# Hybrid decoder layer on eight cores: the last three output blocks in halves of 256 tokens, an earlier convolution load, a later norm product, and wider spacing of weight casts

**Trace summary.** One profiled execution on the slowest core, in us unless ns is written; L12 is line 12 of the kernel. 1 busy time (PEld: TensorE's weight loads), 2 busy tenths in 40 slices (PEclk: granted clock), 3 DMA queues, 4 the chain that ended last, 5 costly groups with the idle time before them and its releaser, 6 DMA issues.

```text
span 2504.0 us, 54270 instructions; the slowest of 8 cores (2477.0 to 2504.0 us)
## 1 busy us (share of the span) xinstructions
PE 2278.2 (91%) x19692; PEld 1060.9 (42%) x19692; DVE 1076.3 (43%) x1713; ACT 1654.5 (66%) x1905; POOL 513.8 (21%) x731
## 2 busy tenths in 40 slices
PE   4887879898998979999999999999999999999996
PEld 1343434444444434444444444444444444444442
DVE  3545435535444453433425424333442542453553
ACT  2156567878888677777778767777777777741311
POOL 0133222222222301113013013101301310311401
PEclk9898989999999989999999999999999999999998
DMA  6857747676766856545545654564574465354453
GB/s 158 194 121 172 170 131 178 160 183 138 182 155 171 183 140 156 174 114 147 194 136 132 186 163 109 142 224 105 153 213 117 127 190 165 100 166 152 137 175 103
DMA packets 220369, 389.01 MB, mean 155 GB/s; under 512 B 25168, under 2 KB 143440, under 8 KB 217936
## 3 DMA queue, kind: packets, MB, share of 16 engines
q1 hardware_dynamic: 179200, 267.44, 38.0%
q0 software_dynamic: 40912, 118.10, 19.7%
HBM read 354.64 MB, written 72.81 MB: 171 GB/s over the span
## 4 chain that ended last, share of the span: by engine, by line
PE 63%; ACT 10%; DMA 7%; SPq 6%; issue 6%; DVE 5%; POOL 2%; ACTq 0%; DVEq 0%; POOLq 0%
PE pbig L301 55%; PE pbig L660 8%; ACT s_pt L815 5%; SPq L1582 2%; DMA s_qo<-q_s 2%; DMA s_xs<-xT 2%; POOL s_ssA L1383 1%; DMA s_cv<-conv_s 1%; SPq L1579 1%; DMA s_at<-attn_s 1%; ACT L850 1%; DVE s_hT L1180 1%; DVE s_x L1208 1%; DVE s_tmp L1204 1%; ACT s_rstd L850 1%
## 5 line engine op out<-in xcount | busy, mean ns | idle before, releaser
L815 ACT ACTIVATE s_pt<-pbig,s_btab 128x1024 bf16<-128x1024 f32 x1024 | 1090.6, 1110 | 293.4 <-PE pbig L660 292.4
L301 PE MATMUL pbig<-s_h,s_wr 128*128 128x512 bf16 x2816 | 651.8, 380 | 1.6 <-DVE s_sa L1228 1.0
L660 PE MATMUL pbig<-s_qo,s_kr 64*128 64x512 bf16 x2048 | 330.4, 386 | 96.5 <-ACT s_pt L815 63.0
L301 PEld LDWEIGHTS pbig<-s_vr,s_pt 128*128 128x128 bf16 x8832 | 310.1, 98 | 208.8 <-issue 207.8
L301 PE MATMUL pbig<-s_vr,s_pt 128*128 128x65 bf16 x8832 | 374.2, 195 | 10.3 <-POOL s_pt L1364 9.9
L301 PEld LDWEIGHTS pbig<-s_h,s_wr 128*128 128x128 bf16 x2816 | 261.4, 98 | 286.1 <-issue 8.3
L1228 DVE SCALAR_TENSOR_TENSOR s_sa<-s_th,pbig 128x512 f32<-128x512 f32 x176 | 120.9, 687 | 358.1 <-ACT s_th L975 357.7
L301 PE MATMUL pbig<-s_actA,s_wr 128*128 128x512 bf16 x1024 | 246.0, 382 | 0.0
L1383 POOL TENSOR_TENSOR s_ssA<-s_ssA,s_sqr 128x512 f32<-128x512 f32 x98 | 133.1, 1358 | 498.5 <-ACT s_sqr L947 377.6
L660 PEld LDWEIGHTS pbig<-s_qo,s_kr 64*128 64x128 bf16 x2048 | 74.6, 94 | 341.5 <-issue 340.3
L975 ACT ACTIVATE s_th<-pbig 128x512 f32<-128x512 f32 x176 | 105.0, 597 | 147.3 <-PE pbig L301 146.6
(11 more groups left out here) (151 smaller groups left out, 2191.1 us busy)
## 6 DMA issues: line engine op xcount, KB each, us to landing
s_wr<-wg_b SPq DMA_DIRECT2D x88, 512.0 KB, 5.3
s_wr<-wu_b SPq DMA_DIRECT2D x88, 512.0 KB, 6.4
s_wr<-wd_b SPq DMA_DIRECT2D x128, 352.0 KB, 3.8
s_vr<-v_s SPq DMA_DIRECT2D x224, 130.0 KB, 7.1
s_kr<-k_s SPq DMA_DIRECT2D x224, 128.0 KB
s_xs<-xT POOLq DMA_DIRECT2D x48, 512.0 KB, 7.7
s_u<-u_s POOLq DMA_DIRECT2D x32, 540.0 KB, 9.3
s_x<-xT POOLq DMA_DIRECT2D x32, 512.0 KB, 8.6
```

Source lines behind the costliest of these rows:

```text
L301: return tensor.matmul(out, lhsT=lhsT, rhs=rhs, start=start, stop=stop, **kw)
L660: ins = tensor.matmul(pb[b], lhsT=kring[un % NKV][r:r + 64, k0:k0 + 128], rhs=qo[hn % NQ][r:r + 64, :], start=True, stop=True)
L815: scalar.activation(out=pt[g % NPT][:, 1024 * half:1024 * half + 1024], in_=pflat[:, 1024 * half:1024 * half + 1024], func=AF.Exp, bias=bt ...
```

**Starting point.**

- median of 3 runs: 2507.79 us (2502.84 to 2510.28)
- profiled execution: 2505.57 us
- its span, slowest core: 2504.0 us (cores 2477.0 to 2504.0)
- granted TensorE clock by core: 0.964 to 0.972 of full
- PE busy: 2278.2 us, 91% of the span
- ACT, DVE, POOL busy: 66%, 43%, 21%
- chain that ended last: PE 63%, ACT 10%, DMA 7%, SP queue 6%, DVE 5%
- PE busy in the last of 40 slices: 6 tenths

**Computes.**

```python
def rmsnorm(x, g):
    return x * lax.rsqrt(jnp.mean(x * x, axis=-1, keepdims=True) + EPS) * g
...
    h = rmsnorm(x, g_mix_pre[l])
    proj = h @ w_in[l]
    a_val, a_gate, q, k, v, f_logit = jnp.split(proj, splits, axis=-1)
    u = causal_depthwise_conv(a_val * jax.nn.sigmoid(a_gate), conv_w[l], conv_b[l])
    conv_out = jax.nn.silu(layernorm(u, conv_ln_g[l], conv_ln_b[l]))
    log_f = jax.nn.log_sigmoid(f_logit + b_forget[l])
    attn = forgetting_attention(heads(q), heads(k), heads(v), log_f.transpose(0, 2, 1))
    mix = jnp.concatenate([conv_out, attn_out], axis=-1) @ w_out[l]
    x = x + rmsnorm(mix, g_mix_post[l])
    h = rmsnorm(x, g_ffn_pre[l])
    y = (jax.nn.silu(h @ w_gate[l]) * (h @ w_up[l])) @ w_down[l]
    x = x + rmsnorm(y, g_ffn_post[l])
```

**Change tried.** The output blocks 5 to 7 of the last chunk are computed for tokens 0 to 255 and then for tokens 256 to 511, and the closing norm, its residual add and its stores follow for each half. The squares of these blocks go as tiles of their own into the product with ones, instead of being added on VectorE. ScalarE issues a logarithm on a spare tile earlier. GpSimd's two rows of the closing step move to VectorE. The load of the convolution tile is placed after FFN group 3 instead of 5 (for chunks 1 to 7). In the last chunk the norm product of chunk 6 is placed after group 2 instead of 0. The casts are spaced by 12.8 modelled microseconds instead of 10.5.

```diff
-                T["f_load", 0] = clock[0]
+                T["cv_load", 0] = T["f_load", 0] = clock[0]
...
+        def last_down():
+
+            for t in range(2):
+                for ob in range(5, 8):
+                    b = bank("d", LAST, ob, t)
+                    for f in range(NFB):
+                        use = 38 * LAST + 22 + 2 * ob + f // 11
+                        W = wr[use % NWR]
+                        if t == 0 and f % 11 == 0:
+                            pe.wait_ge(d_wr[use % NWR], 16 * (use // NWR + 1))
+                        ins = mm(pb[b][:, 0:256], W[:, f % 11 * 128:f % 11 * 128 + 128], act_tile(f)[:, 256 * t:256 * t + 256], f == 0, f == NFB - 1)
+                    ins.then_inc(pe_d, 2)
+                    T["dh", ob, t] = clock[0]
+                    freed[b] = (a_Y, 8 * LAST + 3 * t + ob + 1)
+                    yield NFB * 0.11
+                    if t == 1 and ob == 5:
+                        yield from last_stats(0)
+            yield from last_stats(1)
+
+        def last_stats(t):
+            b = bank("n", 3, LAST, t)
+            pe.wait_ge(v_fin, 2)
+            out = pb[b][:, 0:256]
+            for k in range(2):
+                mm(out, ones_bf[:], hlA[:, k, 256 * t:256 * t + 256], k == 0, False)
+            for k in range(3):
+                pe.wait_ge(a_Y, 8 * LAST + 3 * t + 6 + k)
+                ins = mm(out, ones_bf[:], sq[:, 3 * t + k, 0:256], False, k == 2)
+            ins.then_inc(pe_n, 1)
+            T["n", 3, LAST, t] = clock[0]
+            freed[b] = (a_ln, NCH + len(norms) + t)
+            yield 5 * 0.11
...
                     yield from up(j, fg)
-                    if fg == 0 and j > 0:
+                    if fg == (2 if j == LAST else 0) and j > 0:
                         yield from stats(3, j - 1)
                     if j == 0 and fg == 0:
                         T["u4go", LAST] = clock[0]
@@ -626,18 +659,20 @@
                     if j == 0 and fg == 3:
                         yield from conv_stats(LAST)
                     if j < LAST:
+                        if fg == 3:
+                            T["cv_load", j + 1] = clock[0]
                         if fg == 5:
                             yield ("need", j + 1)
                             T["f_load", j + 1] = clock[0]
                         elif 6 <= fg <= 9:
                             yield from out_proj(j + 1, (2 * fg - 12, 2 * fg - 11))
-                for ob in range(8):
+                for ob in range(8 if j < LAST else 5):
                     if j < LAST and ob == 0:
                         yield from stats(1, j + 1)
                     if j < LAST and ob == 5:
                         yield from stats(2, j + 1)
                     yield from down(j, ob)
-            yield from stats(3, LAST)
+            yield from last_down()
...
+            yield T["d", LAST, 0, 1] + 3.0
+            act.wait_ge(g_cs, NOWN)
+            scalar.activation(out=c1[:, 0:1], in_=epsb[:, 0:1], func=AF.Ln)
+            for t in range(2):
+                half = rstd[:, 256 * t:256 * t + 256]
+                m = NCH + len(norms) + t
+                yield T["n", 3, LAST, t] + 0.3
+                act.wait_ge(v_r, 8 * (NCH + len(norms) - 1))
+                act.wait_ge(pe_n, len(norms) + t)
+                scalar.activation(out=half, in_=pb[bank_of["n", 3, LAST, t]][:, 0:256], func=AF.Ln, bias=epsb[:, 0:1], scale=1.0 / D).then_inc(a_ln, 1)
+                act.wait_ge(a_ln, m)
+                scalar.activation(out=half, in_=half, func=AF.Exp, scale=-0.5).then_inc(a_r, 1)
...
+            act.wait_ge(pe_cl, 2 * NOWN)
+            for t in range(2):
+                for ob in range(5, 8):
+                    yield T["dh", ob, t] + 0.3
+                    act.wait_ge(pe_d, 16 * LAST + 2 * (3 * t + ob) + 2)
+                    act.wait_ge(v_y, 8 * LAST + 3 * t + ob + 1)
+                    scalar.activation(out=sq[:, 3 * t + ob - 5, 0:256], in_=pb[bank_of["d", LAST, ob, t]][:, 0:256], func=AF.Square).then_inc(a_Y, 1)
...
-                if which == 3 and j == LAST:
-                    for n, k in enumerate(range(6)):
-                        yield t0 + 1.7 * n
-                        dve.wait_ge(a_r, NCH + m)
-                        c = chained(vector.tensor_tensor(out=tmp[n % 2][:], in0=mix[:, k, :], in1=rstd[:], op=ALU.mult))
-                        dve.wait_ge(v_own, c)
-                        vector.tensor_tensor(out=X[:, k, :], in0=tmp[n % 2][:], in1=X[:, k, :], op=ALU.add).then_inc(v_r, 1)
                     continue
...
+            for t in range(2):
+                for n in range(4):
+                    yield T["n", 3, LAST, t] + 2.4 + 1.4 * n
+                    dve.wait_ge(a_r, NCH + len(norms) + t)
+                    dve.wait_ge(v_y, 8 * LAST + 8 + 3 * t)
+                    rows = lambda a: a[:, 2 * n:2 * n + 2, 256 * t:256 * t + 256]
+                    y = tmp[n % 2][:].rearrange("p (a t) -> p a t", a=2)
+                    c = chained(vector.tensor_tensor(out=y, in0=rows(mix), in1=rstd[:, 256 * t:256 * t + 256].unsqueeze(1).to_broadcast([128, 2, 256]),
+                                                     op=ALU.mult))
+                    dve.wait_ge(v_own, c)
+                    vector.tensor_tensor(out=rows(x1[LAST % 2]), in0=y, in1=rows(x1[LAST % 2]), op=ALU.add).then_inc(v_r, 1)
...
-        def last_sum():
-            for k in range(5, 8):
-                yield T["d", LAST, k, 1] + 2.1
-                dve.wait_ge(a_Y, 8 * LAST + k + 1)
-                if k == 5:
-                    dve.wait_ge(g_Y, 9 * LAST + 4)
-                else:
-                    dve.wait_ge(v_fin, k - 5)
-                vector.tensor_tensor(out=ssV[:], in0=ssV[:], in1=sqr[1][:], op=ALU.add).then_inc(v_fin, 1)
-            dve.wait_ge(v_fin, 3)
+            for t in range(2):
+                for ob in range(5, 8):
+                    yield T["dh", ob, t] + 0.35
+                    dve.wait_ge(pe_d, 16 * LAST + 2 * (3 * t + ob) + 2)
+                    vector.tensor_scalar(out=mix[:, ob, 256 * t:256 * t + 256], in0=pb[bank_of["d", LAST, ob, t]][:, 0:256],
+                                         scalar1=V(V_GFPOST + ob), scalar2=None, op0=ALU.mult).then_inc(v_y, 1)
+
+        def last_split():
+
+            yield T["d", LAST, 4, 1] + 4.5
+            dve.wait_ge(g_Y, 9 * LAST + 4)
             dve.wait_ge(pe_n, stat_no(3, LAST - 1))
             vector.tensor_copy(out=hlA[:, 0, :], in_=ssV[:]).then_inc(v_fin, 1)
-            dve.wait_ge(v_fin, 4)
+            dve.wait_ge(v_fin, 1)
             vector.tensor_tensor(out=hlA[:, 1, :], in0=ssV[:], in1=hlA[:, 0, :], op=ALU.subtract).then_inc(v_fin, 1)
...
-        def last_rows():
-            m = NCH + stat_no(3, LAST)
-            X = x1[LAST % 2]
-            for n, k in enumerate((6, 7)):
-                yield T["n", 3, LAST] + 2.4 + 3 * n
-                pool.wait_ge(a_r, m)
-                c = chained(gpsimd.tensor_tensor(out=sqr[n][:], in0=mix[:, k, :], in1=rstd[:], op=ALU.mult))
-                pool.wait_ge(g_own, c)
-                gpsimd.tensor_tensor(out=X[:, k, :], in0=sqr[n][:], in1=X[:, k, :], op=ALU.add).then_inc(g_out, 1)
...
-                yield 140.0 + 10.5 * n
+                yield 140.0 + 12.8 * n
...
-                yield T["f_load", j] + 0.2
+                yield T["cv_load", j] + 0.2
...
-            for n, k in enumerate((0, 1, 2, 6, 3, 4, 7, 5)):
-                yield T["n", 3, j] + 10.0 + n
-                if k < 6:
-                    sp.wait_ge(v_r, r_before(m) + k + 1)
-                else:
-                    sp.wait_ge(g_out, k - 5)
-                sync.dma_start(out=yT_d[j, :, k:k + 1, :], in_=X[:, k:k + 1, :]).then_inc(d_y[j % 2][k // 2], 16)
+            for t in range(2):
+                for g in range(4):
+                    yield T["n", 3, LAST, t] + 4.0 + 1.4 * g
+                    sp.wait_ge(v_r, r_before(m) + 4 * t + g + 1)
+                    sync.dma_start(out=yT_d[j, :, 2 * g:2 * g + 2, 256 * t:256 * t + 256],
+                                   in_=X[:, 2 * g:2 * g + 2, 256 * t:256 * t + 256]).then_inc(d_y[j % 2][g], 16)
 
         start = [max(T["c3", j], T["q", j, 3], T["k", 2 * j + 1, 3]) + 12.0 for j in range(NOWN)]
         unit_end = [steps_before(j, h) + 2 * u + 1 for j in range(NOWN) for h in range(NH) for u in range(j + 1)]
```

More of the change, by code:

```diff
@@ L266, in build_program @@
                                 "sa", "act", "y"))
-    g_set, g_w4, g_own, g_cs, g_F, g_csq, g_sel, g_A, g_Y, g_out = (sem("g_" + n) for n in ("set", "w4", "own", "cs", "F", "csq", "sel", "A", "Y", "out"))
+    g_set, g_w4, g_own, g_cs, g_F, g_csq, g_sel, g_A, g_Y = (sem("g_" + n) for n in ("set", "w4", "own", "cs", "F", "csq", "sel", "A", "Y"))
     v_fin, v_suf, v_raw, v_off, v_at = (sem("v_" + n) for n in ("fin", "suf", "raw", "off", "at"))
@@ L280, in build_program @@
     T, bank_of = {}, {}
```

(47 more changed lines are left out.)

**After the run.** New time over old: 0.9929, so faster.

| | before | after |
|---|---|---|
| median of 18 runs each | 2526.38 us | 2497.96 us |
| ratio after to before | | 0.9929, interval 0.9906 to 0.9953 |
| profiled execution | 2505.57 us | 2512.03 us |
| its spans by core | 2477.0 to 2504.0 us | 2461.4 to 2510.4 us |
| mean of its eight spans | 2493.2 us | 2480.2 us |

On the 2507.79 us known before the forecast the ratio stands for 17.8 us (11.8 to 23.6).

What follows compares the result with a forecast made beforehand. The prediction saw a closing chain with nothing beside it and TensorE's waits before it. Gains of 8.5, 4, 4 and 0, together 16.5 us off 2507.8, gave 2491.5 us, range 2481 to 2501.

Steps and rivals of the forecast that it cites:

- The closing step in halves of 256 tokens: After the last output block: tail falls from 22.9 to about 14.4 us, a gain of 8.5 us.
- dearer products: Last output blocks: 132 products of 256 columns cost TensorE perhaps 1 us more than 66 of 512.
- the wait behind VectorE's queue: Closing step: pairs of the first half still queued when the last block must be drained add about 1.5 us.
- The last store: End of the closing step: the store was counted at 3.0 us.
- the four pairs of multiply and add: Second half's closing step on VectorE: four pairs of 1.5 us, 6.0 us.
- the way from the last product to the second half's factors: Closing step: drain and square 1.0 us, products 0.4, logarithm and exponential 1.0, semaphores 0.5.
- The casts further apart: Casts off TensorE's chain, last issued at 861.4, loads from 1082.9: later finish does no harm, counted 0.
- The rival named in the forecast: Longer-running casts crowd output weights and first convolution tile, eating the gain: 2508 us; chance of within 0.3%: 0.11.
- The convolution tile sooner: TensorE's waits for this tile after the first block, 7.8 us, go, some handed to the attention tile: 4 us.
- The later norm product: Wait of 4.6 us for the last but one norm's sums, where no attention fills the gap; two groups hide it: 4 us.

Runs made afterwards that it cites:

- the three small parts together: Earlier convolution load, later norm product and casts 12.8 apart, against the kernel before, closing step as before: ratio 0.9959 (0.9936 to 0.9982), mean span 2489.6 us.

**Why the sum was near and its terms were not.**

The forecast was 2491.5 us, 16.3 us or 0.65% under the 2507.8 us known then (its terms add up to 16.5). The measured ratio of 0.9929 (0.9906 to 0.9953) is 0.71%. That the two are near is luck. The forecast expected 8.5 us from the closing step, 4 from the convolution tile, 4 from the later norm product and nothing from the casts. The runs show about 11 us from the first, no settled gain from the second, none from the third, and 5 to 6 us from the casts. The main cause of the faster kernel is the closing step in halves with its shorter sum of squares (10.9 us of mean span with it alone), and the second is the wider spacing of the casts.

- **The closing step in halves of 256 tokens: the main cause, 10.8 us, mechanism right, size too small.** With it alone the mean span of the eight cores fell by 10.9 us (2499.1 to 2488.2, standard error 1.8). The forecast counted 8.5: from the last product to the end 14.4 us in place of 22.9, with 1 us for dearer products in it. Measured were 11.5 us in place of 23.1, and 0.8 for the products. The term that was sized worst is the wait behind VectorE's queue: 1.5 us were counted for work of the first half that stands ahead of the drain, which is VectorE's reading of the last output block. The drain began 0.1 us after the last product, and the first half's work held up the second half's by 0.7 us, from 2501.46 to 2502.20. The last store took 2.5 us and not 3.0, the four pairs of multiply and add 5.7 and not 6.0, and the way from the last product to the second half's factors 2.6 and not 2.9.
- **What in it pays.** A kernel with whole rows, the table load moved ahead and no GpSimd beside VectorE still needed 20.1 us from the last product to the end, so 8.6 of the 11.6 us come with the halves and with the squares that skip the sum on VectorE. In the old order nothing could be scaled until all 512 tokens had been squared and summed, and now most of the first half's work lies under the second half's products. About 2.2 us of the 8.6 are the sum and the two splits that no longer stand between the last square and the product with ones; this share is read from the timelines and no run has it alone. The page "ScalarE: Activation LUTs" of the Trainium skill, under "What ACT_TABLE_LOAD costs", has about 1283 ns for the load and about 1380 for a drain. The trace agrees with the first (1.28 us) and shows nothing of the second, as the logarithm started 1.29 us after the load did; ScalarE had been idle before it.
- **The casts further apart: forecast 0, measured 5 to 6 us net. This step failed.** The forecast read that the last cast was long done before the first load of its weights, and took a transfer that nobody waits for to be free. With the casts alone the mean span fell by 6.2 us (standard error 1.7). The ratio of the slowest cores, 0.9983 (0.9950 to 1.0015), does not settle it by itself, but the stages do: all three kernels with the wide spacing reached the first output projection at 866 to 870 us, the four with the old one at 875 to 882, and TensorE's wait for the query tiles between 225 and 340 us fell from 16 to 20 us to 10 to 12, in the mean of the cores. With the wide spacing the casts then run into the first FFN, whose up groups grew from 161 to 166 or 167 us. With only the first 20 casts further apart the FFN stayed at 160.4.
- **How the casts do it stays open.** The casts may share their way with transfers on which TensorE does wait: on one core an issue on SyncE's queue took 15.1 us, with a query load behind it, and 9.4 us with the whole change. But TensorE's wait there was 13.9 us before and 13.8 after, and with the casts alone the issue still took 13.7 us. No run tells the lower rate of the casts from their other places.
- **The rival named in the forecast** was that longer running casts would crowd the tiles of the first output projection, for a time of 2508 us. The stretch with those tiles did not grow (74.4 us before and after); the cost came one stage later, 4.5 to 6 us in the first FFN, and the gain ahead of it was larger.
- **The convolution tile sooner: forecast 4 us. This step failed.** The forecast read 7.8 us of waits for this tile after the first chunk on the slowest core, where the mean of the cores was 4.3, and expected half to be kept. The waits went, as said, but in the trace with this part alone the 4.3 us came back as a wait for the attention tile, which is needed by the second half of the same group of products: 5.4 us before, 9.6 with the earlier load. The forecast had allowed for such an exchange at half; it was whole. Its worth in time is not settled: the three small parts together gave 9.5 us and the casts alone 6.2, a difference of 3.3 with a standard error of 1.7.
- **The later norm product: forecast 4 us, nothing gained. This step failed at the reading of a row.** The wait of 4.6 us for GpSimd's sums was put down to the product that moves. It belongs to another product, between output blocks of chunk 6; it is 4.6 us before and after on all eight cores, and the last chunk's up groups take 77.4 us in each kernel. A line number of a helper names no place, the timeline does.
- **The level of the absolute time.** Three runs had given 2507.8 us. Later runs of the same kernel had medians of 2516.3 and 2517.3 us, and the changed kernel had 2492.2. A range of 20 us around an absolute time left room for the size of the change, and little for a level that moves by 9 us between sets of runs.

**What to carry to other kernels.**

A tail in which one engine after the other works on whole rows is shortened by cutting the last rows, so that the first part's scaling and storing lie under the second part's products; read off first that the cut products cost little more (38.9 against 38.1 us here). Background transfers with slack need not be free: compare the stages over all cores with the traffic spread differently, and see whether moving it moves the cost too, as it did here into the first FFN. Before pricing a wait, find its place in the timeline, and where two loads feed the same group of products, moving one of them may only hand the wait to the other.

**What the runs showed of the hardware.**

- A DMA issue on SyncE's queue is not of fixed length: the same kind took 0.54 and 15.14 us, and between 340 and 700 us the time by which the issues were longer than 0.7 us each summed to 135 to 151 us with the casts close and to 112 to 120 with them apart. Single long issues stayed, up to 18.3 us in the changed kernel. The DMAs behind such an issue were issued after it: the one that follows the 15.14 us from 295.00 came at 310.19.
- An add of 128x512 float32 on VectorE took 0.69 us alone, and 1.56 us beside a GpSimd operation of the same shape. The page "SBUF — State Buffer" of the Trainium skill, under "SBUF: two separate sides", has VectorE and GpSimd taking turns with an exclusive lock on one pair of ports. The trace agrees: six pairs beside GpSimd took 12.35 us, eight pairs alone 11.3, so the two rows given to GpSimd gained nothing.
- Products of 256 columns ran at nearly full rate: the stretch of the last output blocks, with 132 of them and the five of the first half's norm in place of 66 of 512, took 38.9 us against 38.1, so 0.8 us more.
